# Where a DRAM-to-DRAM copy of cache rows is issued: with the first chunk of V0 instead of K0

## The edit

The wait ahead of the copy is for the start of the first chunk of V0 (26 chunks finished) instead of that of K0 (10 chunks finished). The small copy of `cache_a` behind it goes along.

```diff
-            pool.wait_ge(chunk_done, FIRST[("K", 0)])
+            pool.wait_ge(chunk_done, FIRST[("V", 0)])
             far = lambda t: t.rearrange("(a i) c -> a i c", i=16)[:, 8:16]
             pool.dma_start(far(o["keep_b3"]), far(a["cache_b3"])).then_inc(far_kept, 16)
             pool.dma_start(o["keep_a"], a["cache_a"][DT:P]).then_inc(kept, 16)
```

## The program it belongs to

```python
q, k, v, gates = split(x @ w_in)                       # rope on q and k
for g, (win, dil) in enumerate(((128, 1), (512, 4), (2048, 16))):
    buf = concatenate([cache_b[g], stack([k, v])], 1)
    o, lse = gathered_window_attn(q, buf, dil)         # query i reads rows Lb + i - j*dil
    b_s[g] = buf[:, buf.shape[1] - min(win, PAST_LEN + T):]   # rows kept, an output
h = layer_norm(ALPHA * x + (ga * (o_a @ w_a) + gb * (o_b @ w_b)) @ w_out)
y = layer_norm(ALPHA * h + square(relu(h @ w_ff1 + b1)) @ w_ff2 + b2)
```

## Baseline

| | before |
|---|---|
| time, median of 3 runs | 812.83 us (810.99 to 814.48) |
| profiled execution, its own time | 811.56 us |
| span of its slowest core | 809.8 us |
| TensorE matmul busy | 605.4 us (75%) |
| VectorE, ScalarE, GpSimd busy | 117.4, 92.6, 30.3 us |
| HBM traffic, mean | 326 GB/s |
| DMA queue of the weights, share of 16 engines | 91.3% |
| DMA queue that GpSimd issues to | 5.8% |

### Its profile

One profiled execution on the slowest core, in us unless ns is written; L12 is line 12 of the kernel. 1 busy time (PEld: TensorE's weight loads), 2 busy tenths in 40 slices (PEclk: granted clock), 3 DMA queues, 4 the chain that ended last, 5 costly groups with the idle time before them and its releaser, 6 DMA issues.

```text
span 809.8 us, 6656 instructions; the slowest of 8 cores (800.6 to 809.8 us)
## 1 busy us (share of the span) xinstructions
PE 605.4 (75%) x2800; PEld 228.0 (28%) x2800; DVE 117.4 (14%) x214; ACT 92.6 (11%) x168; POOL 30.3 (4%) x79
## 2 busy tenths in 40 slices
PE   4598999989929997776686876666666667666664
PEld 1365545433305341221132321212111212112221
DVE  0352523113103201211120000000000000000004
ACT  0322123111303231101000000000000000000000
POOL 5000000000120020000000000000000000000000
PEclk9699999989979999999989999999999999999998
DMA  8999999999999999999999999999999999999991
GB/s 259 349 343 226 330 329 340 294 333 331 331 338 325 341 321 330 332 319 341 343 348 341 326 346 339 345 334 345 340 340 344 332 348 340 336 346 342 336 337 52
DMA packets 37205, 262.59 MB, mean 324 GB/s; under 512 B 4576, under 2 KB 4608, under 8 KB 6912
## 3 DMA queue, kind: packets, MB, share of 16 engines
q1 hardware_dynamic: 34472, 247.87, 91.3%
q0 software_dynamic: 2704, 14.30, 5.8%
HBM read 256.65 MB, written 7.73 MB: 326 GB/s over the span
## 4 chain that ended last, share of the span: by engine, by line
DMA 61%; PE 33%; DVE 1%; issue 1%; ACT 1%; POOL 1%; SPq 0%; ACTq 0%; POOLq 0%; DVEq 0%
DMA s_raw<-in_w_dram 54%; PE psum L877 17%; DMA s_raw<-in_x_oth_dram 3%; PE psum L889 3%; PE psum L902 3%; PE psum L903 2%; DMA s_kvc<-in_kT_b_dram 2%; PE psum L908 2%; PE psum L1002 1%; DMA out_keep_b_dram<-s_mask_sb 1%; PE psum L1061 1%; DMA out_k_new_dram<-s_knat 1%; PE psum L952 1%; PE psum L965 1%; PE psum L888 1%
## 5 line engine op out<-in xcount | busy, mean ns | idle before, releaser
L877 PE MATMUL psum<-s_raw,s_actT 128*40 128x512 f32 (+2 forms) x1088 | 263.5, 612 | 81.8 <-DMA s_raw<-in_w_dram 75.3
L877 PE MATMUL psum<-s_raw,s_uT 128*40 128x512 f32 (+1 forms) x512 | 126.4, 609 | 57.3 <-DMA s_raw<-in_w_dram 55.7
L877 PEld LDWEIGHTS psum<-s_raw,s_actT 128*40 128x40 f32 (+1 forms) x1088 | 74.8, 130 | 239.9 <-issue 137.5
L877 PEld LDWEIGHTS psum<-s_raw,s_uT 128*40 128x40 f32 (+1 forms) x512 | 32.3, 128 | 135.2 <-issue 131.9
L779 DVE TENSOR_TENSOR s_scratch<-psum,s_vecs 128x160 f32<-128x160 f32 x16 | 5.2, 324 | 360.4 <-PE psum L1136 360.4
L523 ACT ACTIVATE s_ue<-psum 104x512 f32<-104x512 f32 x16 | 9.6, 597 | 362.2 <-PE psum L877 362.2
L877 PE MATMUL psum<-s_raw,s_mT 128*40 128x512 f32 x128 | 32.1, 624 | 16.4 <-DMA s_raw<-in_w_dram 16.4
L902 PE MATMUL psum<-s_whi,s_xol 128*112 128x512 f32 (+1 forms) x96 | 36.3, 386 | 2.4 <-ACT s_whi L544 2.4
L903 PE MATMUL psum<-s_whi,s_xoh 128*112 128x512 f32 (+1 forms) x96 | 35.1, 374 | 0.0
L877 PE MATMUL psum<-s_raw,s_oT 128*40 128x512 f32 x96 | 24.5, 635 | 12.2 <-DMA s_raw<-in_w_dram 12.2
L888 PE MATMUL psum<-s_raw,s_xp 128*64 128x512 f32 x64 | 31.2, 639 | 0.0
(11 more groups left out here) (199 smaller groups left out, 319.7 us busy)
## 6 DMA issues: line engine op xcount, KB each, us to landing
s_raw<-in_w_dram SPq DMA_DIRECT2D x233, 1024.0 KB, 28.7
s_kvc<-in_kT_b_dram POOLq DMA_DIRECT2D x1, 2304.0 KB, 17.9
s_kvc<-in_v_b_dram POOLq DMA_DIRECT2D x1, 2304.0 KB, 15.3
out_keep_b_dram<-in_cache_b_dram POOLq DMA_DIRECT2D x1, 2048.0 KB, 19.5
s_raw<-in_x_oth_dram SPq DMA_DIRECT2D x2, 896.0 KB, 24.5
out_keep_b_dram<-s_kvc POOLq DMA_DIRECT2D x7, 256.0 KB, 18.5
out_keep_b_dram<-s_mask_sb POOLq DMA_DIRECT2D x4, 256.0 KB, 8.6
s_raw<-in_w_dram SPq DMA_DIRECT2D x2, 512.0 KB, 25.7
```

Source lines behind the costliest of these rows:

```text
L877: mm = pe.matmul(out[low:low + x.shape[-1], 0:cols], x, w[:, t], start=first and t < 2, stop=last and t >= tiles - 2)
```

## Measured

New time over old: 1.0117, so slower.

The kernel with the change took 822.48 us (median of 6 runs, 820.8 to 823.62) against 813.18 us (810.99 to 814.48) before: the ratio is 1.0117, with a 95% interval of 1.0100 to 1.0134. The change made it slower by about 9.3 us; 815.0 us was forecast. The profiled execution took 823.57 us, and the span of its slowest core, core 6, is 821.8 us.

What follows compares the result with a forecast made beforehand. The prediction took transfers to bound the kernel from 152 us on, with TensorE the limit earlier in the wide chunks of K0 and V0. 4.2 us lost at K0 less 1.9 won in V0 gave 2.3 later: 815.0 us, range 809.5 to 819.5.

Steps and rivals of the forecast that it cites:

- The frame: Whole kernel: transfers bound it from 152 us on, so the end moves only with unused DMA time before that; no bytes removed.
- The price of the copy: At K0, 60 to 80 us: 2.4 MB of weights moved against 6.7 MB at 337 GB/s, so about 12.7 us displaced.
- The 1.9 us won back in V0: In V0, the moved copy fills an existing DMA hole, a share of 0.76 over 8 us, winning 1.9 us.
- TensorE would hardly feel the copy in V0: In V0, TensorE should hardly feel the copy, since the weights arrive there 8.5 us sooner.
- the term for K0: In K0, about 8.5 us won where 12.7 would be needed, since the queue runs dry before one load: 4.2 us lost.
- One such load alone takes 3 us: In K0, the load issued at 93.4 us takes 3 us alone, so about 8.5 us are won.
- The load that the prediction followed: In K0, issued at 93.4 us, landing near 105 us; its issue waits for TensorE, so it can't land 12.7 us sooner.
- The rival of the prediction: In K0, the queue stays filled, only 1.9 us are won and copy contention ends: about 808 us; no chance of its own.
- The chance: Whole kernel: faster by over 0.5% 0.10, within 0.5% 0.62, slower by over 0.5% 0.28.

## Review

### Why the prediction was wrong

**The main cause.** Moving the copy from K0 to V0 takes it out of time in which the DMA engines have nothing else to do. In the wide chunks of K0 (chunks that are multiplied in three more passes), TensorE needs 7.6 to 9.6 us for a chunk while a load takes 3 us at full rate, so the ring of ten buffers fills and the loads stop. With the copy gone from there, the DMA share from 80 to 96 us fell from 1.00 to 0.34, 10.6 us of idle DMA, and 1.9 us of it is won back at V0. From 152 us on the kernel is bound by its transfers, so the rest comes back at the end: 8.7 us by this sum, 9.3 us measured. With the copy left out altogether the hole was there too (a share of 0.46) and the kernel won only 1.3 us, although the copy displaces 12.7 us of weights; issued late in the feed-forward, it cost 13 us against before; done at both places, it cost 13 us as well, with the DMA share from 80 to 96 us back at 0.99.

**What held.** The frame was right: the end moves with idle DMA time ahead of 152 us, and no bytes are removed. The price of the copy, put at 12.7 us of weight transfer from the 227 GB/s at K0, was right: the copy at V0 gives 12.9 us (the kernel after moved 243 GB/s from 116 to 140 us, 5.8 MB, of which 2.1 MB are the copy), the one issued late in the feed-forward 12.6 us by its bytes and, against the kernel with no copy, 14.1 us by the time. The 1.9 us won back in V0 came too: on the profiled cores the share of 144 to 152 us went from 0.76 to 1.02; as the mean of the cores it was 0.6 us, as most had no such hole. That TensorE would hardly feel the copy in V0 held too (28.00 of 28 us from 116 to 144 us), but not for the reason given, that the weights arrive there 8.5 us sooner. Behind V0 it waited 3.8 us for a load that took 37.4 us to land, in a stretch in which the DMA engines set the pace anyway.

**The step that failed** is the term for K0: with the copy gone, the weights there would come 8.5 us sooner where 12.7 us would be needed, so only 4.2 us of DMA time are lost. The idle DMA time there was 10.6 us on the profiled core and about 10.2 us as the mean of the cores. With that term in the sum, 10.6 - 1.9 = 8.7 us and about 821.5 us would have stood in place of 815.0. Three readings made it too small.

- "One such load alone takes 3 us" is the share of a 1 MB load in a full queue. Alone, the load issued at 84.3 us took 5.9 us from issue to landing: no bytes moved for the first 1.7 us, then 3.6 us of transfer, then the completion. The load issued at 91.9 us moved its first bytes 2.1 us after its issue. As TensorE sets the time of the issue, the DMA engines stay idle for that long as well. The Trainium skill, "DMA: Bandwidth & Descriptors", section "Anatomy of one DMA", states a fixed cost of about 2 us per transfer for setup and completion, on GpSimd's path. The 5.9 us here, on SyncE's, less the 3.6 us in which bytes moved, is 2.3 us.
- The load that the prediction followed was issued at 93.4 us before, and landed 11.3 us later. In the kernel after the same load was issued at 91.9 us and landed 6.2 us later. So it won 5.1 us and not about 8.5; over the 8 cores the mean went from 12.0 to 5.5 us.
- It took that one landing for the gain of all weights. Up to 100 us the gain was smaller in bytes: from 60 to 100 us the mean core moved 10.2 MB, all weights, where it had moved 11.3 MB before, of which 2.2 MB were the two copies. That is 1.1 MB or 3.3 us won, and 9.4 of the 12.7 us lost. Why the landings gained more than the bytes did is left open. That the queue would run dry already ahead of that load could be seen before: the load issued at 85.8 us landed at 101.3 us, and 12.7 us sooner is 88.6 us, 2.8 us after its issue, already less than its transfer. So two loads would find an empty queue, and not only the one at 93.4 us.

**The rival of the prediction**, that K0's queue stays filled without the copy, for 808 us, had the hole on the wrong side: the queue ran empty, and for longer.

**The chance** of 0.28 for "slower by over 0.5%" and the upper bound of 819.5 us came from the same term: both took the 4.2 us as sized, where 9.4 to 10.6 us were measured.

### What to carry to other kernels

Where a ring of buffers feeds an engine that is slow for a while, the DMA engines fall idle, and a profile may not show it, since some other transfer sits in the hole: a DMA share of 1.00 does not say that the time is worth anything. To price a move of such a transfer, count what the loads could use without it, by the rate at which the ring frees its buffers, and not what the transfer displaces by its bytes. A transfer that nothing waits for belongs where the ring is full, and ahead of the stretch where transfers set the pace.

### What the runs showed of the hardware

- A copy from DRAM to DRAM took about twice its bytes out of the weight stream: 2.1 MB copied displaced about 4.3 MB of loads at K0, at V0 and late in the feed-forward, 12.6 to 12.9 us. It was issued by GpSimd, the loads by SyncE. The Trainium skill, "DMA: Bandwidth & Descriptors", section "Issuing engines are not separate DMA queues", says that transfers of all issuing engines interleave on the same 16 DMA engines; the trace agrees: from 116 to 144 us the 16 engines are busy with and without the copy (share 1.00 and 1.01) and move 259 GB/s with it, 343 GB/s without.
- The copy's own time to landing hardly told its surroundings apart: 19.5 us at K0, 19.6 us at V0, 20.0 us just behind K0 and 19.9 us late in the feed-forward. Yet against the kernel with no copy it was nearly free in the first place (1.3 us) and cost 9 to 14 us in the others.
- With the copy at V0 the weight loads were slow to land: the one issued at 122.5 us took 37.4 us, where the one issued at 124.0 us before took 21.5 us. TensorE stayed busy through V0 in both, on the chunks that the ring already held, and then waited 3.8 us for the slow load.
